# Sums of squares finished by the adding lane, one product with ones per norm, in two fused transformer blocks

**Profile.** The page is one execution under the profiler, slowest core; times in us unless marked ns, Lnnn a source line. Parts: engine busy times, 40 slices in busy tenths (PEclk is TensorE's granted clock), DMA queues, the critical chain, the costliest instruction groups (busy, mean ns, idle before and its releaser), DMA issues.

```text
span 2420.0 us, 31233 instructions
## 1 busy us (share of the span) xinstructions
PE 2394.5 (99%) x12350; PEld 1930.9 (80%) x12350; DVE 1413.4 (58%) x2297; ACT 1093.2 (45%) x1792; POOL 400.7 (17%) x311
## 2 busy tenths in 40 slices
PE   9999999999999999999999999999999999999998
PEld 7577688888877777888888778788888888888887
DVE  5887558758644456664666655555556435553543
ACT  4455654324435545442444466644435324441442
POOL 0001322202200001220221310012122213220222
PEclk9999999999999999999999999999999999999999
DMA  5222144434422214443442320021110433232231
GB/s 173 70 83 75 61 158 133 163 100 136 138 89 86 88 48 170 131 157 105 131 148 67 118 75 19 19 86 48 49 36 22 132 111 110 88 115 76 96 116 59
DMA packets 70081, 235.00 MB, mean 97 GB/s; under 512 B 8016, under 2 KB 10064, under 8 KB 69552
## 3 DMA queue, kind: packets, MB, share of 16 engines
q1 hardware_dynamic: 69936, 233.01, 29.7%
HBM read 226.08 MB, written 4.28 MB: 95 GB/s over the span
## 4 chain that ended last, share of the span: by engine, by line
PE 66%; DVE 2%; ACT 1%; issue 1%; DMA 1%; POOL 0%; SPq 0%; DVEq 0%; ACTq 0%
PE psum L449 17%; PE psum L451 17%; PE psum L450 17%; PE psum L2573 2%; PE psum L1072 1%; PE psum L1097 1%; PE psum L1116 1%; PE psum L1987 1%; PE psum L1989 1%; PE psum L1988 1%; PE psum L1247 1%; PE psum L1258 1%; PE psum L1270 1%; PE psum L2539 1%; PE psum L2538 1%
## 5 line engine op out<-in xcount | busy, mean ns | idle before, releaser
L449 PE MATMUL psum<-hH,wH 128*128 128x512 f32 (+1 forms) x1904 | 766.0, 402 | 4.9 <-DVE hL L607 2.6
L451 PE MATMUL psum<-hH,wL 128*128 128x512 f32 (+1 forms) x1904 | 740.7, 389 | 0.0
L450 PE MATMUL psum<-hL,wH 128*128 128x512 f32 (+1 forms) x1904 | 739.2, 388 | 0.0
L436 DVE TENSOR_TENSOR wL<-raw,wH 128x1024 fp32r<-128x1024 f32 (+2 forms) x353 | 445.0, 1261 | 368.3 <-ACT wH L431 366.6
L431 ACT ACTIVATE wH<-raw 128x1024 fp32r<-128x1024 f32 (+2 forms) x353 | 363.6, 1031 | 517.7 <-PE psum L451 516.2
L449 PEld LDWEIGHTS psum<-hH,wH 128*128 128x128 f32 x1904 | 358.3, 188 | 104.1 <-issue 37.4
L451 PEld LDWEIGHTS psum<-hH,wL 128*128 128x128 f32 x1904 | 357.8, 188 | 74.6
L450 PEld LDWEIGHTS psum<-hL,wH 128*128 128x128 f32 x1904 | 358.8, 188 | 62.0 <-issue 1.0
L1821 POOL TENSOR_TENSOR sg<-sg,cv 128x512 f32<-128x512 f32 x66 | 95.1, 1440 | 695.3 <-ACT sg L1652 695.3
L449 PE MATMUL psum<-gH,wH 128*128 128x512 f32 x506 | 197.4, 390 | 0.0
L450 PE MATMUL psum<-gL,wH 128*128 128x512 f32 x506 | 196.9, 389 | 0.0
(11 more groups left out here) (387 smaller groups left out, 3534.8 us busy)
## 6 DMA issues: line engine op xcount, KB each, us to landing
raw<-in_up SPq DMA_DIRECT2D x132, 512.0 KB, 3.7
raw<-in_dn SPq DMA_DIRECT2D x48, 704.0 KB, 4.1
raw<-in_win SPq DMA_DIRECT2D x56, 512.0 KB, 3.7
mbuf<-in_wmod SPq DMA_DIRECT2D x48, 512.0 KB, 3.8
raw<-in_we SPq DMA_DIRECT2D x33, 512.0 KB, 3.7
raw<-in_wq SPq DMA_DIRECT2D x24, 512.0 KB, 3.7
tm<-toep SPq DMA_DIRECT2D x32, 256.0 KB, 4.3
raw<-in_wo SPq DMA_DIRECT2D x32, 256.0 KB, 2.6
```

Of the source, the lines that this page charges most:

```text
L436: ve.do.tensor_tensor(flat_of(wLb, n), flat_of(rawb, n), flat_of(wHb, n).bitcast(F), ALU.subtract).then_inc(*w_lo.up(n))
L449: pe.do.matmul(o, H[:, k, :], high(k), start=k == 0, stop=False)
L450: pe.do.matmul(o, H[:, k, :], low(k), start=False, stop=False)
L451: ins = pe.do.matmul(o, L[:, k, :], high(k), start=False, stop=k == kt - 1)
```

**Starting point.**

| | before |
|---|---|
| median of three runs | 2421.41 us |
| the profiled execution | 2421.77 us |
| its span | 2420.0 us |
| TensorE (PE) busy | 2394.5 us, 99% |
| VectorE (DVE) busy | 1413.4 us, 58% |
| ScalarE (ACT) busy | 1093.2 us, 45% |
| GpSimd (POOL) busy | 400.7 us, 17% |
| granted TensorE clock | 0.998 |

**Computes.**

```python
def rmsnorm(x, g):
    x32 = x.astype(jnp.float32)
    y = x32 * lax.rsqrt(jnp.mean(x32 * x32, axis=-1, keepdims=True) + RMS_EPS)   # RMS_EPS = 1e-6
    return (y * g.astype(jnp.float32)).astype(x.dtype)

def first_block(x, ...):
    for layer in range(2):
        h = rmsnorm(x, attn_norm[layer])
        ...                                   # projections, attention
        x = x + mixed @ w_o[layer]
        h = rmsnorm(x, ffn_norm[layer])
        x = x + conv_ffn(h, w_up[layer], conv_w[layer], conv_b[layer], w_down[layer])
    return rmsnorm(x, final_norm)

def second_block(x, c, ctx, ...):             # x is what first_block returns
    ...
        h_lat = rms_norm(x, norm_mix[l]) * (1.0 + m_lat[:, :, 1]) + m_lat[:, :, 0]
        h_ctx = rms_norm(ctx, norm_mix[l]) * (1.0 + m_ctx[1]) + m_ctx[0]
    ...
```

**Modification.** Everywhere but in the norms that are done in token halves, the adding lane adds all seven squares after the first, and TensorE makes one product of ones (`pe_total`). In three places this product is also issued later: in the second layer's attention after the second weight tile of the second unit instead of after the first unit, and in the first block's two feed-forwards after the first "g" unit instead of after the first "v" unit. At the end of the first block, GpSimd adds square 6 as well, and VectorE makes tile 7's g²x² + eps·x² in one instruction from a column g²+eps made ahead. ScalarE's two instructions on tile 7 for this go, and four products with ones are left of six.

```diff
@@ -240,7 +240,6 @@
     mjunk = sb("mjunk", [128, D])
     ctxT = sb("ctxT", [128, KD, CTX], at=ctx_at)
-    sq_eps = sb("sq_eps", [128, S], at=ctx_at)
     top[0] = ctx_at + 8192
     cbc = [sb("cbc0", [128, D]), cbc1]
@@ -369,6 +368,7 @@
     sg2, sgv = signal("sg2"), signal("sgv")
     d_c, mo_c, mo_v = several("d_c", 2), signal("mo_c"), signal("mo_v")
+    gain_e = signal("gain_e")
     bl, rr_mm, rr_a = signal("bl"), signal("rr_mm"), signal("rr_a")
     rp_u, rp_c, rp_d, d_rot = signal("rp_u"), signal("rp_c"), signal("rp_d"), several("d_rot", 2)
@@ -498,12 +498,8 @@
     def pe_total(pe, z, n):
-        pe.wait_ge(*(ss_v if z == "attn0" else ss_p).at((z, 5)))
-        pe.do.matmul(bank[7][:, :n], C("ones"), ssum[:, :n], start=True, stop=False)
-        pe.wait_ge(*sq_s.at((z, 6)))
-        pe.do.matmul(bank[7][:, :n], C("ones"), sq[0][:, :n], start=False, stop=False)
-        pe.wait_ge(*sq_s.at((z, 7)))
-        pe.do.matmul(bank[7][:, :n], C("ones"), sq[1][:, :n], start=False, stop=True).then_inc(*tot.up(z))
+        pe.wait_ge(*(ss_v if z == "attn0" else ss_p).at((z, KD - 1)))
+        pe.do.matmul(bank[7][:, :n], C("ones"), ssum[:, :n], start=True, stop=True).then_inc(*tot.up(z))
     def ac_scale(ac, z, n, to=rs):
@@ -685,7 +681,7 @@
         for n in range(1, 3):
             ve_low(ve, n)
-        for k in range(1, 6):
+        for k in range(1, KD):
             add_square(ve, ss_v, "attn0", k, S)
@@ -804,9 +800,9 @@
                 if i == 7 and x.kind == "qi" and x.c == 4:
                     pe_index_key(pe)
-                if i == 7 and layer and x.u == 0:
+                if i == 1 and layer and x.u == 1:
                     pe_total(pe, "attn1", S)
-                if i == 7 and layer and x.u == 1:
+                if i == 2 and layer and x.u == 2:
                     pe_factor(pe, 1)
                 yield
@@ -883,7 +879,7 @@
                 else:
                     ve.do.tensor_tensor(kT[:, x.c % 3, :], x.bank, rs[:], ALU.mult).then_inc(*ev_v.up(x.n))
-                if layer and x.u == 1:
+                if layer and x.kind == "k" and x.u == 1:
                     ve_factor(ve, 1)
             elif x.kind == "wo":
@@ -1421,7 +1417,8 @@
     def po_squares(po, z, m, n=S):
-        if 1 <= m <= 5:
+        last = {"ffn2": 5, "final": 5, "end1": 6}.get(z, KD - 1)
+        if 1 <= m <= last:
             add_square(po, ss_p, z, m, n)
@@ -1523,7 +1520,7 @@
                         pe.wait_ge(*x_s.at(((f"wo{layer}", 1), 7)))
                     pe_unit(pe, at[up, u], h_part(pe, z, bank[b]))
-                    if layer < 2 and n == 0 and what == "v":
+                    if layer < 2 and n == 0 and what == "g":
                         pe_total(pe, z, S)
@@ -1564,19 +1561,15 @@
         pe.wait_ge(*rs_ln.at("ctx"))
-        pe.wait_ge(*ss_p.at(("end1", 5)))
+        pe.wait_ge(*ss_p.at(("end1", 6)))
         pe.do.matmul(bank[7], C("ones"), ssum[:], start=True, stop=False)
-        pe.wait_ge(*sq_s.at(("end1", 6)))
-        pe.do.matmul(bank[7], C("ones"), sq[0][:], start=False, stop=False)
         pe.wait_ge(*x_s.at((("dn1", 1), 5)))
-        pe.wait_ge(*sgv.at("eps"))
+        pe.wait_ge(*sgv.at("sum"))
         pe.do.matmul(bank[6], C("ones"), ssum_g[:], start=True, stop=False)
     def pe_last_sums(pe):
-        pe.wait_ge(*sg2.at(7))
-        pe.do.matmul(bank[6], C("ones"), hf[0][:], start=False, stop=False)
-        pe.wait_ge(*sg2.at("eps"))
-        pe.do.matmul(bank[6], C("ones"), sq_eps[:], start=False, stop=True).then_inc(*rr_mm.up(0))
+        pe.wait_ge(*sgv.at("last"))
+        pe.do.matmul(bank[6], C("ones"), hf[0][:], start=False, stop=True).then_inc(*rr_mm.up(0))
         pe.wait_ge(*sq_s.at(("end1", 7)))
         pe.do.matmul(bank[7], C("ones"), sq[1][:], start=False, stop=True).then_inc(*tot.up("end1"))
@@ -1684,16 +1677,12 @@
                             ac.wait_ge(*cv_v.at((1, 21, "g")))
                             ac.do.activation(ssum_g[:], xt(m), ACT.Square, scale=gain).then_inc(*sg2.up(m))
-                        else:
+                        elif m < 7:
                             if m == 1:
                                 ac.wait_ge(*cv_v.at((1, 21, "v")))
                                 ac.wait_ge(*sgv.at(m - 1))
                             ac.do.activation(hf[0][:], xt(m), ACT.Square, scale=gain).then_inc(*sg2.up(m))
-                        if m == 7:
-
-                            ac.wait_ge(*hl_v.at(("ctx", 7)))
-                            ac.do.activation(sq_eps[:], xt(m), ACT.Square, scale=math.sqrt(EPS)).then_inc(*sg2.up("eps"))
                     if m == 0:
                         ac_last_total(ac, onward[layer])
@@ -1715,6 +1704,10 @@
         if layer < 2:
             ffn_free(ve, layer)
+            if layer == 1:
+                ve.do.tensor_tensor(sc1[:, 57:58], M("final", 7, 8), M("final", 7, 8), ALU.mult).then_inc(*gain_e.up(0))
+                ve.wait_ge(*gain_e.at(0))
+                ve.do.tensor_scalar(sc1[:, 57:58], sc1[:, 57:58], EPS, None, ALU.add).then_inc(*gain_e.up(1))
             ve.wait_ge(*rs_s.at(z))
         else:
@@ -1778,11 +1771,13 @@
                 if half == 1 and layer == 1 and m == 6:
                     ve.wait_ge(*sgv.at(6))
-                    ve.wait_ge(*ss_p.at(("end1", 5)))
+                    ve.wait_ge(*ss_p.at(("end1", 6)))
                     ve.do.scalar_tensor_tensor(ssum_g[:], ssum[:], EPS, ssum_g[:], ALU.mult, ALU.add).then_inc(*sgv.up("sum"))
-                    ve.wait_ge(*sgv.at("sum"))
-                    ve.wait_ge(*sq_s.at(("end1", 6)))
-                    ve.do.scalar_tensor_tensor(ssum_g[:], sq[0][:], EPS, ssum_g[:], ALU.mult, ALU.add).then_inc(*sgv.up("eps"))
+                elif half == 1 and layer == 1 and m == 7:
+
+                    ve.wait_ge(*x_s.at(((down, 1), 7)))
+                    ve.wait_ge(*gain_e.at(1))
+                    ve.do.scalar_tensor_tensor(hf[0][:], xt(7), sc1[:, 57:58], xt(7), ALU.mult, ALU.mult).then_inc(*sgv.up("last"))
                 if layer < 2:
                     ve_mods(ve, layer, mod_down(layer, half, m))
@@ -1873,7 +1868,7 @@
         lane.wait_ge(*gl_s.at((1, 1, HALF - 1)))
         lane.wait_ge(*sq_s.at(("end1", 7)))
-        lane.wait_ge(*ss_p.at(("end1", 5)))
+        lane.wait_ge(*ss_p.at(("end1", 6)))
         lane.wait_ge(*sgv.at(6))
         lane.wait_ge(*mod_last(47))
```

**After the run.** Run time stayed within half a per cent, down by 0.3%.

The changed kernel takes 2414.56 us, the median of seven runs (2412.97 to 2415.90), beside 2421.49 us for the kernel before on the same chips (seven runs). The ratio is 0.997, with a 95% interval of 0.9958 to 0.9981: 6.9 us faster, 0.3%.

The account below looks back on a forecast made before the run. TensorE was taken to bound the kernel wherever the change acts: 2421.4 us less 9.5 for dropped products, plus 0.7 for the first norm's wait and 0.3 for small new waits, gave 2412.9 us, range 2410.3 to 2416.5.

Parts of the forecast that it names:

- TensorE's shorter stream: Whole kernel: TensorE bounds it, busy 2394.5 of 2420.0 us; products leaving its stream save 9.5 us together.
- What one product is worth: Products of ones with 512 columns: each adds 0.86 us; two dropped in each first-block norm save 1.72 us, 6.9 in all.
- the context's norm: Context's norm, 256 columns: its two dropped products are worth about half, 0.9 us.
- The first norm: First norm: VectorE must add square 7 after the last square, so TensorE waits about 0.7 us.
- The late factor: Feed-forwards: the factor comes up to some 4 us later, but VectorE is expected to catch up.
- The way in which the time could have ended on the slow side: Feed-forwards and attention: TensorE waits for weights' low parts, about 5 us in both and 4 us; about 2427 us, slower chance 0.03.
- The meeting of the blocks: Where the blocks meet: two of six products go, saving 1.7 us; one stands ahead of the factor's logarithm.
- small new waits: Not placed at any one norm: 0.3 us added to the sum of 2412.6 us.

**Why the prediction was right, and which terms were off.**

The forecast was 2412.9 us, 8.5 us less than before. Measured were 2414.56 us in the median, 6.9 us less, and 8.0 us less by the profiled spans (2420.0 and 2412.0 us).

**The cause is TensorE's shorter stream, as forecast.** TensorE is busy for 99% of the span, and the change takes twelve products with ones out of it. With all the rest of the change kept and the one product of each of the five norms merely made three times, the kernel took 2422.09 us, 7.5 us over the changed kernel, where ten products at 0.86 us (0.43 with half the columns) make 7.7. Had the time come from the new order of work, or from the shorter way to the factor where the blocks meet, that kernel would have stayed near the changed one. The other two of the twelve products, where the blocks meet, were worth 2.0 us.

**What one product is worth was read rightly from the distance of starts.** A product of ones shows two instructions of 0.59 us, but such products start 0.86 us apart. By products laid side by side, dropping two of them brought 1.70 us in each of the two feed-forwards' norms and 1.48 us in the second attention's, where 1.72 each was forecast; the context's norm, with half the columns, brought 0.84 us where 0.9 was forecast. The Trainium skill states the mechanism (TensorE: Matmul & The Clock Gate, Step-by-step: what each phase is for): the drain of one matmul overlaps the filling of the next, so that a stream pays for columns, not for latency. The traces agree: half the columns, half the worth. In its section Back-to-back issue gap it gives about 216 ns for an isolated matmul of 512 columns and 131 ns as the spacing in a sustained stream. In this case's streams the main products start 220 to 230 ns apart, and the two instructions of a float32 product 430 ns apart; the measurement decides, and 131 ns isn't seen here.

**The first norm was mis-sized.** The forecast took 1.7 us for its two products less a wait of 0.7 us, for one more add behind the last square, so 1.0 us. The wait was 1.13 us in the profiled execution: the square was ready at 21.22 us, 0.26 us later than before, and VectorE's last add ended at 22.15, so the add and the handoff to it took 0.93 us; the add alone takes 0.69, and TensorE started 0.14 us after its end. The 0.26 us weren't the change's: VectorE's first add began 0.25 us later in that execution. With the products of ones at their earlier places, where VectorE began 0.32 us sooner, the wait was 0.72 us. What the norm gave in the end was about 0.7 us: three kernels with the new norm stood 0.64 to 0.67 us ahead of the kernel before at 333 us, and the changed kernel with the first norm alone as before stood 0.03 us behind it.

**A new wait at the second attention wasn't in the sum but in its allowance.** The forecast gave this norm the full 1.72 us. It gave 1.48, because one of GpSimd's added adds ran beside VectorE's conversion of weights, which then took 1.47 us instead of 1.23; TensorE waited 0.41 us instead of 0.17 for VectorE's next result. So adds on GpSimd weren't quite free. All five kernels with the added adds show this, with waits of 0.41 to 0.42 us.

**The late factor cost nothing, as forecast.** In the first feed-forward VectorE first used the factor at 342.26 us, where it had been 339.20 before, and the low part of the next weights behind it came 3.1 us later (343.04 after 339.98). But TensorE's stream stayed 2.36 us ahead from there to the end of the first feed-forward. With the products of ones back at their earlier places, VectorE had the factor at 336.85 us and the kernel took 2414.72 us, the same. The way in which the time could have ended on the slow side, TensorE waiting about 5 us in each feed-forward and 4 us in the attention for weights' low parts, took place nowhere.

**The meeting of the blocks was worth 2.0 us, for 1.7 forecast.** The stream was 6.38 us ahead before it and 8.37 us after it. With the meeting alone as before, it stayed 6.3 us ahead at the same place. The way from its first product of ones to the factor's logarithm fell from 9.77 to 8.05 us, by the two products (the forecast had put one of them on this way), and the rest of the opening moved with the stream.

**The small terms partly cancelled, and that is luck.** The forecast had set 0.3 us aside for small new waits. Against it stand 0.3 us too much for the first norm and the 0.24 us of the second attention; the meeting gave 0.3 us more than forecast. And of the 8.37 us, 0.4 was given back in the second block's recurrence, where TensorE waits for VectorE's copy (vr), which stands behind the load of the decay masks. From the load's issue to the cast that reads it, 6.06 us passed before (1575.01 to 1581.07) and 6.55 after (1566.57 to 1573.12). That load's time varies from trace to trace, with no order that goes with the change: it was 5.69 us with the products at their earlier places, and 6.89 us with the first norm alone as before, where TensorE waited 1.2 us.

**What stays open** is the last 1.1 us between the profiled gain, 8.0 us, and that of the medians, 6.9 us. The profiled execution of the changed kernel took 2413.75 us, 0.8 us under its median. Its seven runs spread over 2.9 us, which is wide enough to hold the difference. The last section shows two sources of such a spread, but which of the timed runs had which can't be told from times.

**What to carry to other kernels.**

Where TensorE is busy for 99% of the span, each instruction that leaves its stream is worth the distance of its start to the next one's, here 0.86 us for a float32 product of 512 columns, and adds on engines with slack cost little as long as the last one ends before TensorE gets there. That condition must be checked at each place: the same exchange gave 1.7 us where other products could cover the adds and 0.7 us at the start, where TensorE waited for them. And a GpSimd add that runs beside VectorE's work can slow it, which here cost 0.24 us at the one place where TensorE waited for VectorE just then. Moving such a product to a later place brought no time here; it is a margin for the adds.

**What the runs showed of the hardware.**

**TensorE's clock falls to half after one stall in the second block, in some executions only.** In all six traces TensorE waits 2.0 us for ScalarE (tile `mixed`) some 70 us into the second block. In the traces of the kernel before, of the changed kernel and of the one with the first norm as before, the granted clock stays at 1.00 after it. In the other three it falls to 0.50, which is 1.2 GHz instead of 2.4, within 0.7 us of the first product behind the stall, and the stream loses 1.6 us by it. The changed kernel's stretches (start:end, length, busy time and number of instructions of PE, PEld, DVE, ACT and POOL, then PEclk, DMA share and GB/s):

```profile
1365.00:1367.50 2.50, 0.68 (x3) 0.21 (x2) 2.50 (x6) 1.86 (x5) 2.10 (x2) 1.00 0.65 203
1368.00:1371.00 3.00, 3.00 (x14) 2.27 (x13) 3.00 (x4) 1.13 (x2) 1.01 (x1) 1.00 0.00 1
```

The same stretches with the products at their earlier places:

```profile
1365.00:1367.50 2.50, 0.71 (x4) 0.25 (x2) 2.50 (x6) 1.83 (x5) 2.13 (x2) 1.00 0.66 205
1368.00:1371.00 3.00, 3.00 (x8) 2.33 (x9) 3.00 (x4) 1.16 (x2) 1.04 (x1) 0.50 0.00 0
```

The work before the stall is as good as the same in both, and the stall is 2.04 us in both; eight matmuls run in the 3 us instead of fourteen. Why the clock falls in three executions and not in the others isn't shown. This is why the spans of the kernels with the early places (2412.8 us), with the meeting as before (2414.8 us) and with each norm's product made three times (2420.2 us) aren't compared directly. The Trainium skill (TensorE: Matmul & The Clock Gate, What's actually happening) says that the clock has these two levels and that the point near a kernel's start at which it changes varies between runs of one kernel. These traces show no other level, and at the start the last rise to 2.4 GHz comes anywhere from 7.2 to 14.8 us.

**VectorE's conversion of weights takes longer beside a GpSimd add.** In the first feed-forward of the kernel before, no add runs beside this conversion:

```profile
332.20 1.22 DVE L436 TENSOR_TENSOR wL<-raw,wH 128x1024 fp32r<-128x1024 f32 x1
```

In the changed kernel an add starts 0.1 us ahead of it:

```profile
332.47 1.33 POOL L498 TENSOR_TENSOR ssum<-ssum,sq 128x512 f32<-128x512 f32 x1 [2.50 <-ACT sq L491]
332.57 2.31 DVE L436 TENSOR_TENSOR wL<-raw,wH 128x1024 fp32r<-128x1024 f32 x1
```

It takes 2.31 or 2.32 us in all five kernels with the added adds. In the one kernel without them it takes 1.22 us; what slows it isn't shown beyond this. VectorE had slack there, so TensorE didn't wait. At the second attention, where the two overlap only for 0.4 us, it takes 1.47 or 1.48 us instead of 1.23, and there TensorE waits 0.24 us more.

**The load of the decay masks takes 5.7 to 6.9 us** from issue to the cast that reads it, over six traces. Where it took 5.7 or 5.8 us TensorE shows no wait for VectorE's copy behind it; at 6.06, 6.55 and 6.89 us it waits 0.4, 0.8 and 1.2 us. (VectorE's cast of the decay masks is followed by a load of another mask into the same tile, 4.6 to 4.7 us in all six, then by its casts and by the copy.) In the changed kernel, from its chain of waits by engine:

```profile
DVE decR L2668 <- DMA E<-in_decay: 2.6, 1, 2.6
PE psum L2513 <- DVE vr L1998: 0.8, 1, 0.8
```

The fall of the clock, 1.6 us, and the wait behind this load, up to 1.2 us, are as large as the smaller parts of this change, so that those parts could be told only by laying the streams side by side.
